# Order of the first gate products and handling of the last output tile in a hybrid encoder layer

**Profile.** The page is one execution under the profiler, slowest core; times in us unless marked ns, Lnnn a source line. Parts: engine busy times, 40 slices in busy tenths (PEclk is TensorE's granted clock), DMA queues, the critical chain, the costliest instruction groups (busy, mean ns, idle before and its releaser), DMA issues.

```text
span 1045.5 us, 17730 instructions; the slowest of 8 cores (1036.6 to 1045.5 us)
## 1 busy us (share of the span) xinstructions
PE 972.5 (93%) x5821; PEld 481.7 (46%) x5928; DVE 552.1 (53%) x1046; ACT 409.7 (39%) x707; POOL 119.7 (11%) x189
## 2 busy tenths in 40 slices
PE   0589999999999989899999999989999999999996
PEld 0334444444445545455555554444444444444442
DVE  4653345444337747466666756653643735437243
ACT  1152444444335526263535442245244252442411
POOL 1010011112100101010100000010211212112011
PEclk9999999999999989999999999989999999999998
DMA  8996789998878879889989654353446344463241
GB/s 264 315 265 181 223 201 211 226 226 195 190 194 252 202 216 223 250 257 218 263 201 275 183 165 108 120 180 143 161 165 220 139 162 164 172 229 122 101 161 80
DMA packets 132416, 204.49 MB, mean 196 GB/s; under 512 B 82230, under 2 KB 90422, under 8 KB 125160
## 3 DMA queue, kind: packets, MB, share of 16 engines
q1 hardware_dynamic: 123368, 178.19, 56.7%
q0 software_dynamic: 8960, 25.17, 10.5%
HBM read 160.99 MB, written 50.74 MB: 203 GB/s over the span
## 4 chain that ended last, share of the span: by engine, by line
PE 83%; DMA 8%; DVE 2%; SPq 2%; issue 2%; ACT 1%; POOL 0%; DVEq 0%; POOLq 0%; ACTq 0%
PE ps L686 27%; PE ps L733 21%; PE ps L665 20%; PE ps L775 9%; DMA sb_T<-taps_scratch 3%; PE ps L678 2%; DMA sb_ada<-w_ada 2%; DMA sb_ada<-w_in 2%; SPq L415 2%; PE ps L713 1%; PE ps L651 1%; PE ps L695 1%; DMA conv_scratch<-sb_Gw 1%; ACT sb_junk L815 0%; DVE sb_cst L1027 0%
## 5 line engine op out<-in xcount | busy, mean ns | idle before, releaser
L665 PE MATMUL ps<-sb_wa,sb_hT 128*128 128x512 bf16 x999 | 225.6, 383 | 7.9 <-DVE sb_wa L946 4.1
L686 PE MATMUL ps<-sb_hT,sb_wb 128*128 128x512 bf16 x992 | 228.9, 383 | 1.7
L665 PEld LDWEIGHTS ps<-sb_wa,sb_hT 128*128 128x128 bf16 x1024 | 100.2, 99 | 127.6 <-issue 13.5
L686 PEld LDWEIGHTS ps<-sb_hT,sb_wb 128*128 128x128 bf16 x1024 | 98.3, 99 | 108.9 <-issue 4.7
L733 PE MATMUL ps<-sb_wout,sb_ybt 128*128 128x512 bf16 x510 | 120.7, 379 | 0.1
L733 PE MATMUL ps<-sb_wout,sb_sga 128*128 128x512 bf16 x490 | 118.7, 379 | 1.2
L686 PE MATMUL ps<-sb_hT,sb_wg 128*128 128x512 bf16 x503 | 113.3, 384 | 0.6 <-issue 0.2
L775 PE MATMUL ps<-sb_wb,sb_hT 128*128 128x512 bf16 x495 | 112.2, 379 | 1.0
L989 DVE SCALAR_TENSOR_TENSOR sb_Gt<-sb_th,ps 128x512 bf16<-128x512 bf16 x64 | 43.9, 686 | 107.2 <-ACT sb_th L833 107.2
L909 ACT ACTIVATE sb_sgb<-ps 128x512 bf16<-128x512 f32 x64 | 38.2, 596 | 147.9 <-PE ps L686 147.9
L843 ACT ACTIVATE sb_Gp<-sb_Gw 128x336 bf16<-128x336 bf16 x128 | 94.2, 776 | 2.8 <-DMA sb_Gw<-glu_scratch 2.8
(11 more groups left out here) (70 smaller groups left out, 871.0 us busy)
## 6 DMA issues: line engine op xcount, KB each, us to landing
sb_T<-taps_scratch SPq DMA_DIRECT2D x32, 1024.0 KB, 11.0
sb_xt<-x SPq DMA_DIRECT2D x32, 512.0 KB, 9.2
sb_hT<-hT_scratch SPq DMA_DIRECT2D x16, 1024.0 KB, 8.6
sb_xres<-x SPq DMA_DIRECT2D x32, 512.0 KB, 3.5
out<-sb_xres POOLq DMA_DIRECT2D x32, 512.0 KB, 3.0
sb_Gw<-glu_scratch SPq DMA_DIRECT2D x8, 1344.0 KB, 14.1
conv_scratch<-sb_Gw SPq DMA_DIRECT2D x8, 1029.0 KB
sb_ada<-w_ada SPq DMA_DIRECT2D x16, 512.0 KB, 8.5
```

The costliest lines, as they stand in the source:

```text
L665: mm = pe.matmul(ps[:, bs[s], :], lhsT=hT[:, (t // 4) % 2, j, (t % 4) * 128:(t % 4) * 128 + 128], rhs=wa[:, s, j, 512 * u:512 * u + 512], ...
L686: mm = pe.matmul(ps[:, b, :], lhsT=w[:, j, c * 128:(c + 1) * 128], rhs=hT[:, n % 2, j, :], start=(j == 0), stop=(j == KD - 1))
```

**Timings so far.**

| what | value |
|---|---|
| time, median of 3 runs | 1045.98 us |
| profiled execution's own time | 1047.08 us |
| its span (slowest core), all cores | 1045.5 us, 1036.6 to 1045.5 us |
| TensorE, VectorE, ScalarE, GpSimd busy | 93%, 53%, 39%, 11% |
| mean granted clock, cores 0 to 7 | 0.986 to 0.993 |
| stage 3 begins (first turning of conv tiles) | 682.2 us |
| a gate product of block 0 (8 matmuls) ends every | 1.73 us at full clock |
| first turning of block 1's conv tiles | 718.91 us |
| last matmul over | 1035.32 us |
| square of the last tile, scaling of the last tile | 1.06 us, 1.28 us |
| share of the chain that ended last | TensorE 83%, DMA 8%, VectorE 2% |

**Computes.**

```python
# x: (8, 4096, 1024); every core has one sequence of 4096 positions
h = rms_norm(x, norm_g) * (1 + scale(c)) + shift(c)
z = h @ w_in                                  # 1024 -> 6144
a, a_glu, a_gate, u, v, b_gate = jnp.split(z, SPLITS, axis=-1)
# group A
a = a * sigmoid(a_glu)
a = depthwise_conv31(a) + conv_b              # along the sequence
y_a = silu(layer_norm(a)) * silu(a_gate)
# group B: w_s mixes positions in chunks of 128, 8 heads
y_b = u * (w_s @ layer_norm(v) + b_s) * silu(b_gate)
x = x + gate(c) * (concat(y_a, y_b) @ w_out)
out = rms_norm(x, final_g)
```

**Modification.** TensorE computes the 8 gate products of block 0 ahead of the first turning of conv tiles instead of behind it; the bank order and ScalarE's order follow. The last tile's square runs in two halves, whose sums VectorE adds; its scaling runs in two halves; and SyncE stores each half, where GpSimd stored the whole tile.

```diff
@@ bank order
-    for hh in range(2):
-        P.take(("tr", hh), 2)
     for i in range(2):
         for c in range(8):
             P.take(("gate", i, c))
+        for hh in range(2 - 2 * i):
+            P.take(("tr", hh), 2)
@@ SyncE, at the end
+            for h in range(2):
+                sp.wait_ge(s_fin, NTILE + h)
+                sp.dma_start(out=out_ap[S - 128:S, 512 * h:512 * h + 512],
+                             in_=xres[:, 3, 512 * h:512 * h + 512]).then_inc(st_last[h], 16)
             for k in range(4):
-                sp.wait_ge(st_out[k], 16 * (NTILE // 4))
+                sp.wait_ge(st_out[k], 16 * (NTILE // 4 - (k == 3)))
+            for h in range(2):
+                sp.wait_ge(st_last[h], 16)
@@ GpSimd
+                    if t == NTILE - 1:
+                        break
                     po.wait_ge(s_fin, t + 1)
                     po.dma_start(out=out_ap[t * 128:(t + 1) * 128, :], in_=xres[:, q, :]).then_inc(st_out[q], 16)
@@ TensorE
+            gates(0)
             pe.wait_ge(s_ident, 6)
             for hh in range(2):
                 c_transposes(hh)
-            for i in range(2):
-                gates(i)
+            gates(1)
@@ ScalarE
+            def square_last():
+                t, q = NTILE - 1, 3
+                for n in range(2):
+                    ac.wait_ge(s_add, 2 * t + n + 1)
+                    ac.wait_ge(s_osq, t + n)
+                    if n == 0:
+                        ac.wait_ge(s_oms, t - 3)
+                    ac.activation(out=junk3[:, 0:512], in_=xres[:, q, 512 * n:512 * n + 512], func=AF.Square,
+                                  accum_out=ss2[:, q + n:q + n + 1]).then_inc(s_osq, 1)
...
-            for hh in range(2):
-                conv_silu(hh)
             for i in range(2):
                 ac.wait_ge(st_C[i], 16 * (NB // 2))
                 for c in range(8):
                     gate_silu(i, c)
+                if i == 0:
+                    for hh in range(2):
+                        conv_silu(hh)
@@ VectorE
-                    ve.wait_ge(s_osq, t + 1)
+                    last = t == NTILE - 1
+                    if last:
+                        ve.wait_ge(s_osq, t + 2)
+                        ve.tensor_tensor(out=ss2[:, 3:4], in0=ss2[:, 3:4], in1=ss2[:, 4:5], op=ALU.add).then_inc(s_sum, 1)
+                        ve.wait_ge(s_sum, 1)
+                    else:
+                        ve.wait_ge(s_osq, t + 1)
...
-                    ve.scalar_tensor_tensor(out=xres[:, q, :], in0=xres[:, q, :], scalar=rs2[:, q:q + 1],
-                                            in1=fgmat[:], op0=ALU.mult, op1=ALU.mult).then_inc(s_fin, 1)
+                    for h in range(2 if last else 1):
+                        c0, c1 = (512 * h, 512 * h + 512) if last else (0, D)
+                        ve.scalar_tensor_tensor(out=xres[:, q, c0:c1], in0=xres[:, q, c0:c1], scalar=rs2[:, q:q + 1],
+                                                in1=fgmat[:, c0:c1], op0=ALU.mult, op1=ALU.mult).then_inc(s_fin, 1)
```

More of the change, by code:

```diff
@@ L213, in build_program @@
         crs = put("crs", [128, 2], F32)
-        ss2 = put("ss2", [128, 4], F32)
+        ss2 = put("ss2", [128, 5], F32)
         rs2 = put("rs2", [128, 4], F32)
@@ L279, in build_program @@
         st_out = [sem(f"st_out{k}") for k in range(4)]
+        st_last = [sem(f"st_last{k}") for k in range(2)]
         full = [sem(f"bank_full{b}") for b in range(8)]
@@ L292, in build_program @@
                              "conv_out", "conv_in"))
-        s_cbn, s_cmv, s_cms, s_crs, s_cn, s_sga, s_silu, s_ya, s_add, s_osq, s_oms, s_ors, s_fin = (
+        s_cbn, s_cmv, s_cms, s_crs, s_cn, s_sga, s_silu, s_ya, s_add, s_osq, s_oms, s_sum, s_ors, s_fin = (
             sem(n) for n in ("c_bn", "c_mv", "c_var", "c_rstd", "c_norm", "sga", "c_silu", "ya", "res_add", "out_sq",
-                             "out_ms", "out_rstd", "out_final"))
+                             "out_ms", "out_sum", "out_rstd", "out_final"))
         def emptied(key, m):
@@ L922, in act_prog @@
                 for q in range(4):
-                    square(4 * i + q)
+                    if 4 * i + q < NTILE - 1:
+                        square(4 * i + q)
+                    else:
+                        square_last()
                 if i + 2 < NB:
```

**Outcome.** The kernel now needs 1.0% less time.

| | before | after |
|---|---|---|
| time, median of the same session | 1045.59 us (6 runs) | 1034.60 us (6 runs, 1034.08 to 1035.00) |
| ratio after to before, 95% interval | | 0.9898, 0.9884 to 0.9913 |
| span of the slowest core in the profile | 1045.5 us (core 0) | 1033.1 us (core 5) |
| spans of the 8 cores in the profile | 1036.6 to 1045.5 us | 1023.4 to 1033.1 us |

The kernel is 10.7 us faster, with an interval of 9.1 to 12.1 us (the ratio and its bounds times 1045.59).

A forecast was written before the change was run, and what follows sets the result against it. The prediction took TensorE to bound the kernel where the change acts first, standing still at the switch to the output stage. Gains of 7.1 - 0.5 + 1.3 = 7.9 us gave 1038.0 us, range 1034.5 to 1042.5.

The forecast's parts named there:

- the mechanism at the start of the output stage: Switch from gMLP to output stage: block 0's gate products first remove TensorE's waits and half clock, together 7.1 us.
- the term for the end of the kernel: Last tile: half-block square, SyncE's quicker issue and half the tile already under way, less one small addition: together 1.3 us.
- the wait and the slow turning: First turning in the output stage: runs without a wait in 2.1 us instead of 6.87, a gain of 4.8 us.
- the clock: First gate products after the turning: the half clock from 689.04 to about 693.7 us goes, a gain of 2.3 us.
- The allowance of 0.5 us for block 1's activations: Gate products of block 1: activations land at 698.0 us, just in time for the 698.1 us start; 0.5 us taken off.
- The feared way to no gain: Block 1's activations come 10 us late in the crowd of loads, the clock halves again for 2.3 us; 1048 us.

**Why the prediction was right, and which term was too small.**

The prediction was 1038.0 us, a gain of 7.9 us, in the range 1034.5 to 1042.5. The kernel took 1034.6 us, 10.7 us less than before (9.1 to 12.1). That is inside the range by 0.1 us only, and the forecast gain of 7.9 us is below the measured interval: the mechanism at the start of the output stage was right, but the term for the end of the kernel was less than half of what it measured, and that the range still held was luck in part.

**The main cause was seen.** At the start of the output stage TensorE turned normalized conv tiles that VectorE had not finished. On the slowest core it stood idle for 2.27 and 1.71 us and then ran its next products at a granted clock of 0.50, which is 1.2 GHz. With gate products that need nothing from VectorE put first, the stretch from the start of that stage to the turning of block 1's tiles fell from 36.58 us (35.1 to 36.6 over the cores) to 29.41 us. With this order alone the kernel took 1037.47 us against 1045.09, 7.6 us less (6.4 to 8.9): some seven tenths of the gain.

**Its size was right for the slowest core.** Forecast were 4.8 us for the wait and the slow turning and 2.3 us for the clock, 7.1 us in all; the slowest core's stretch shrank by 7.2 us, the eight by 6.0 us on average. With the wait kept and TensorE busy in it with useless transposes, the clock held at 1.00 and the stretch was 33.71 us. That makes the wait 4.3 us and the clock 1.3 to 2.9 us, 2.9 us on the slowest core. With only four of the eight products ahead, 6.9 us of work, the stretch was again 29.41 us: the last of the four normalized tiles is ready 5.6 us into the stage (687.81 - 682.17 before), and work that lasts until then is enough for the stretch.

**The allowance of 0.5 us for block 1's activations was not needed.** In the kernel after, on its slowest core, they landed 7.3 us after their issue, about 1.1 us before TensorE came to them. The feared way to no gain, that they come 10 us late and the clock halves again, did not occur. Its price was added up wrong as well: 10 us and 2.3 us on top of 1038 make 1050 us, not the 1048 that was written.

**The term for the end was mis-sized.** Forecast were 1.3 us, from a shorter square, a quicker issue and half the tile on its way. From the last residual addition to the end the kernel went from 10.1 to 6.9 us, so 3.2 us; with the new end alone it took 1041.85 us against 1045.09, 3.0 us less (1.4 to 4.7). What the forecast left out is the time between the landing of the last store and the end. The last windows of the kernel before, core 0, whose span ends at 1045.5 us (last columns: DMA share, GB/s), then its last store (KB, us from issue to landing) and the DRAIN, the instruction that closes GpSimd's program (ns, start in us):

```profile
1042.00:1043.00 1.00, 0.00 (x0) 0.00 (x0) 0.00 (x0) 0.00 (x0) 0.00 (x0) 0.50 0.80 324
1043.00:1044.00 1.00, 0.00 (x0) 0.00 (x0) 0.00 (x0) 0.00 (x0) 0.00 (x0) 0.50 0.00 0
out<-sb_xres POOLq DMA_DIRECT2D x1, 512.0 KB, 2.9
L169 POOLq DRAIN  x1: 4966/4966/4966, 1040.4 to 1040.4; - x1
```

And those of the kernel after, core 5, whose span ends at 1033.1 us:

```profile
1032.00:1032.40 0.40, 0.00 (x0) 0.00 (x0) 0.00 (x0) 0.00 (x0) 0.00 (x0) 0.50 0.31 113
1032.40:1033.10 0.70, 0.00 (x0) 0.00 (x0) 0.00 (x0) 0.00 (x0) 0.00 (x0) 0.50 0.00 0
out<-sb_xres SPq DMA_DIRECT2D x2, 256.0 KB, 2.1
L169 POOLq DRAIN  x1: 4526/4526/4526, 1028.4 to 1028.4; - x1
```

Before, the last transfer ends at 1042.95 us and the store counts as landed at 1043.31, but GpSimd's DRAIN, which starts at 1040.36, runs until 1045.32, and the span ends 0.23 us behind it. After, GpSimd's last work is a small computation that ends at 1028.98; its DRAIN ends at 1032.91, 0.27 us behind the landing of the second half (1032.64), and again the span ends 0.23 us later. What the forecast did count, the time from the last addition to the landing, fell from 7.9 to 6.5 us, by 1.4 us against the 1.3 forecast. The time from the landing to the end, which it put at nothing, fell from 2.2 to 0.5 us, by 1.7 us.

With the tile whole and only the issuer changed to SyncE, the time from the start of the last scaling to the end fell from 6.97 to 4.24 us, by 2.7 us. Of these, 1.9 us lie between the landing and the end (2.24 us before, 0.29 us with the issuer changed). Another 0.5 us is that GpSimd began its issue 0.57 us after the scaling was over (1039.81 to 1040.38) and SyncE 0.08 us after it (1036.04 to 1036.12). The last 0.3 us is that the first bytes flowed 1.1 us after GpSimd's issue began (1040.38 to about 1041.5) and 0.8 us after SyncE's (1036.12 to about 1037.0). With everything in halves but GpSimd still storing, the time from the last addition to the end fell only from 10.1 to 9.8 us. The issuer makes nearly all of this part, the halves 0.3 to 0.4 us. Once SyncE stores, the landing and the end of GpSimd's DRAIN lie within 0.3 us of each other, so by these traces an earlier landing alone would bring hardly more.

The Trainium skill, on its page "DMA: Bandwidth & Descriptors", section "Latency and other measured facts", gives about 1 us to the first byte of a DMA from GpSimd and about 0.6 us for one from SyncE. The traces agree in direction: 1.1 us and 0.8 us here.

**What stays open.** On the slowest cores of the two profiles 7.2 us and 3.2 us make 10.4 us; the times moved by 10.7, and the rest lies inside the interval. The profiled spans differ by 2.1 us more because the output stage began at 682.17 us before and at 680.10 after. In the profiles of the six trials, where nothing ahead of that stage was changed either, it began on the slowest core at 678.3 to 681.2 us. That is scatter of the earlier stages, and no gain is put down to it. The trace of the order alone explains 5.6 to 7.2 us of its 7.6, and what the rest of that is, if not scatter, was not settled. With four products ahead instead of eight the gain was 5.0 us (3.1 to 6.9), in another session; whether that is less than with eight was not settled either. No run changed GpSimd's DRAIN by itself, so what it waits for is open.

**What to carry to other kernels.**

Where one engine must wait at a change of stage, look for work whose inputs have long landed and put just enough of it in front: here 6.9 us of products covered the 5.6 us until the last tile was ready, and 13.8 us of them shortened the stretch no further (whether the whole kernel gained from the rest is open). Count the clock with the wait, since two pauses of about 2 us cost 4.3 us directly and another 1.3 to 2.9 us at the halved clock. For the last store of a kernel, measure up to the end of the span, not to the last byte, and look at what closes each engine's program. Here GpSimd's closing DRAIN ended 2.0 us after its store had landed, and of the 2.7 us that another issuing engine was worth, 1.9 us lay there. Cutting the tile in halves was worth 0.3 to 0.4 us.

**What the runs showed of the hardware.**

- When GpSimd issued the last store, the program ended 2.6 to 2.8 us after the last transfer; when SyncE issued it, 0.6 to 1.0 us after, over all cores. All of these kernels stored their earlier output tiles from GpSimd.
- The difference lies behind the landing, in the DRAIN that closes GpSimd's program. It ended 2.01 us after the landing of a whole tile that GpSimd had stored (all cores of four kernels; 2.05 to 2.11 us with two halves). Where SyncE stored, it ended 3.93 us after GpSimd's last computation (all cores of three kernels). Wherever it ended clearly after the landing, the span ended 0.23 us behind it. What happens in the DRAIN no run here shows.
- Seventy transposes of a constant, 128 columns each, between those of the data kept the granted clock at 1.00 where idling let it fall to 0.50. The Trainium skill, on its page "TensorE: Matmul & The Clock Gate", section "Part 4: PE-mode transpose", says that the full clock does not engage for transposes. Here it stayed granted through 102 transposes in a row (680.49 to about 686.7 us; the profile lists them as MATMUL) that followed matmuls; the measurement decides for such a case, and whether transposes would raise the clock from 0.50 was not tried.
- The cost of the halved clock varied from core to core, 1.3 to 2.9 us for the same two pauses, while with the products first the same piece took 29.41 us on every core whose records are complete.
